# Second feed-forward of a two-block layer computed with seven block products for eight, in the slots of the first

## The diff under test

The second feed-forward takes the form of the first. Its first strip pair stays plain. The other ten pairs and the first two of the four output strips go through the six in-place slots, with 3 of 8 pairs of chunks in seven products (2 of 8 in the first of the ten) and 5 of 22 in the output pair; the last two output strips stay plain. Strip a is turned (turn_half) before the last chunk pair, strip b between its two halves. ScalarE copies both turned banks to memory (ab_copy), between its hi chunks, and scales the sums into stg and stg2; the taps of the convolution read the copy and write in place where the result belongs, on VectorE in two parts set between lo chunks; gelu and the product are made in place too. For the last strip the taps lie at chunk pairs 7 and 11 of the output pair. ef4 has four sums for ef's three, so that the raw activations stay for the last two output strips. The diff, cut to its core:

```diff
+D_S2 = (5, 9, 13, 16, 19)
+D_RUNS = (D_S, D_S2)
+PLACES = ((1, 0, 3, 5, 2, 4), (0, 1, 2, 4, 3, 5))
 F_FIRST = 1
...
-            ("o2", 4, KD, 0), ("ffn2", 2 * FT, KD, FT), ("down2", 4, KF, 0)]
+            ("o2", 4, KD, 0), ("ffn2", 2 * F_FIRST, KD, FT), ("down2", 2, KF, 0)]
...
-            couple("ffn2", w_f2, w_f2, 0, DFF, KD, FT)
-            plain("down2", w_fo2, 0, KF, 2)
+            couple("ffn2", w_f2, w_f2, 0, DFF, KD, F_FIRST)
+            for p in run_c:
+                pair_chunks(p)
+            n = Count(PH["down2"][0])
+            for c in range(RING):
+                slot = (n.start + c) % RING
+                sp.wait_ge(f_used, last_in(slot // 2, 1))
+                sp.dma_start(raw[:, slot, :, :], w_fo2[:, CK * c:CK * c + CK, 2 * W:3 * W]).then_inc(raw_in[slot], 16)
+            for c in range(RING, KF // CK):
+                load(n, c, w_fo2[:, CK * c:CK * c + CK, 2 * W:3 * W])
+            tile(n, KF // CK, w_fo2, 3 * W, KF)
...
+                turned_out = p.i - F_FIRST if p.wide else FT
                 if p.no and name == "p1":
                     pe.wait_ge(p1_out, p.no)
+                    if p.run and turned_out:
+                        pe.wait_ge(a_in, turned_out)
                 if p.no and name == "q7":
                     pe.wait_ge(x_ok, p.no)
                 if p.no and name == "q5":
                     pe.wait_ge(y_ok, p.no)
-                    pe.wait_ge(ff_out, p.no if p.stage == "ffn" else n_ffn + 1)
+                    if turned_out:
+                        pe.wait_ge(b_in if p.run else ff_out, turned_out)
                 return True
...
+            def plain_pair(p, k, begun, between=None):
 
                 end = k == p.nk - 1
                 for h, names in enumerate((("c11", "c21"), ("c12", "c22"))):
+                    if h and between:
+                        between(p)
                     c = p.chunk(k, h)
-                    outs = ((c11, c21), (c12, c22))[h]
+                    outs = results_of(p)[h]
                     pe.wait_ge(f_lo, c + 1)
...
-            def turn_both(k, a_read):
-                pe.wait_ge(staged, k)
-                pe.wait_ge(acc_free[PH["ffn2"][1] % 2], a_read)
-                for pair, src in ((0, stg), (1, stg2)):
-                    for kb in range(4):
-                        for t in range(TT):
-                            last = nc.tensor.transpose(mis[pair][:, kb, t * P:(t + 1) * P],
-                                                       src[:, t, kb * P:(kb + 1) * P], ident[:, :])
-                last.then_inc(turned, 1)
+            def turn_half(m, pair):
+                pe.wait_ge(staged, stages(i6 + m) - 1 + pair)
+                src, done = ((stg, a_turned), (stg2, b_turned))[pair]
+                for kb in range(4):
+                    for t in range(TT):
+                        last = nc.tensor.transpose(mis[pair][:, kb, t * P:(t + 1) * P],
+                                                   src[:, t, kb * P:(kb + 1) * P], ident[:, :])
+                last.then_inc(done, 1)
+
+            def turn_b(p):
+                pe.wait_ge(y_ok, p.no + 1)
+                turn_half(p.i - 1, 1)
 
...
-            with pe.Fori(1, FT) as i:
-                n = Count(n0, i, 2 * per)
-                tile(n, 0, KD, xb, tiles_of(t0, i, 2), t0 % 2,
-                     hook={4: lambda: turn_both(i * 2 + (stages(i6) - 2), i * 2 + (t0 - t0 % 2))})
-                tile(n, per, KD, xb, tiles_of(t0 + 1, i, 2), (t0 + 1) % 2)
-            even = t0 - t0 % 2 + 2 * FT
+            for p in run_c:
+                begun = set()
+                for k in range(p.nk):
+                    between = None
+                    if p.wide and k == p.nk - 1:
+                        pe.wait_ge(x_ok, p.no + 1)
+                        turn_half(p.i - 1, 0)
+                        between = turn_b
+                    if p is e0 and k == 2:
+                        pe.wait_ge(a_in, FT - 1)
+                        turn_half(FT - 1, 0)
+                        pe.wait_ge(b_in, FT - 1)
+                        turn_half(FT - 1, 1)
+                    if p is e0 and k % 2 == 0:
+                        pe.wait_ge(side, i6 + k // 2 + 1)
+                    if k in p.forms:
+                        strassen(p, k, begun)
+                    else:
+                        plain_pair(p, k, begun, between)
             n0, t0, _, per = PH["down2"]
-            tile(Count(n0), 0, KF, ff, tiles_of(t0), t0 % 2, sides=i6,
-                 hook={4: lambda: turn_both(stages(i6 + FT - 1), even)})
-            tile(Count(n0), per, KF, ff, tiles_of(t0 + 1), (t0 + 1) % 2)
-            tile(Count(n0), 2 * per, KF, ff, tiles_of(t0 + 2), (t0 + 2) % 2)
-            by_token(Count(n0), 3 * per, KF, ff, tiles_of(t0 + 3), (t0 + 3) % 2, per - RING, half_done=down2_half)
+            pe.wait_ge(tile_sum, 4 * (e0.no + 1) - 2)
+            tile(Count(n0), 0, KF, [ff_hi, ff_lo], tiles_of(t0), t0 % 2)
+            pe.wait_ge(tile_sum, 4 * (e0.no + 1))
+            by_token(Count(n0), per, KF, [ff_hi, ff_lo], tiles_of(t0 + 1), (t0 + 1) % 2, per - RING,
+                     half_done=down2_half)
...
+            def scaled(p):
+
+                act.wait_ge(tile_sum, 4 * (p.no + 1))
+                for src, dst in zip(sums_of(p), (stg, stg2)):
+                    for t in range(TT):
+                        last = nc.scalar.activation(dst[:, t, :], src[:, t, :], ACT.Copy, scale=rs_x3[:, t:t + 1])
+                    last.then_inc(staged, 1)
+
+            def ab_copy(m):
+                act.wait_ge(a_turned, m + 1)
+                for src, dst, done, ready in ((mis[0], a_sb, a_in, a_turned), (mis[1], b_sb, b_in, b_turned)):
+                    act.wait_ge(ready, m + 1)
+                    act.wait_ge(ff_out, FT + m)
+                    for half in range(2):
+                        last = nc.scalar.activation(dst[:, 2 * half:2 * half + 2, :], src[:, 2 * half:2 * half + 2, :],
+                                                    ACT.Copy)
+                    last.then_inc(done, 1)
+
+            def tap(m):
+                act.wait_ge(a_in, m + 1)
+                for q in range(4):
+                    kb = 4 * m + q
+                    last = nc.scalar.activation(ff_raw[:, kb, :], a_sb[:, q, :], ACT.Identity,
+                                                bias=vec[:, V_CB + kb:V_CB + kb + 1],
+                                                scale=vec[:, V_CW + 2 * KF + kb:V_CW + 2 * KF + kb + 1])
+                last.then_inc(conv_tap, 1)
+
+            def gelu(m):
+                act.wait_ge(conv_ok, m + 1)
+                x = ff_raw[:, 4 * m:4 * m + 4, :]
+                nc.scalar.activation(x, x, ACT.Gelu_apprx_tanh).then_inc(gelu_ok, 1)
+
+            first_chunks(run_c[0])
+            f_hi_of(run_c[0], 1, 1)
+            f_hi_of(run_c[0], 2, 0)
+            for p in run_c[:n_ffn]:
+                f_hi_of(p, 2, 1)
+                if p.i > F_FIRST:
+                    tap(p.i - 2)
+                    scaled(run_c[p.i - F_FIRST - 1])
+                f_hi_of(p, 3, 0)
+                f_hi_of(p, 3, 1)
+                f_hi_of(p, 4, 0)
+                t_hi_of(p, 3)
+                f_hi_of(p, 4, 1)
+                if p.i > F_FIRST:
+                    gelu(p.i - 2)
+                f_hi_of(p, 5, 0)
+                f_hi_of(p, 5, 1)
+                f_hi_of(p, 6, 0)
+                t_hi_of(p, 5)
+                for k, h in ((6, 1), (7, 0), (7, 1)):
+                    f_hi_of(p, k, h)
+
+                p1_copy(p)
+                after = run_c[p.i - F_FIRST + 1]
+                if after is e0:
+                    ff_split_hi(0, 1)
+                    ff_split_hi(1, 1)
+                f_hi_of(after, 0, 0)
+                f_hi_of(after, 0, 1)
+                ab_copy(p.i - 1)
+                if 0 in after.forms:
+                    t_hi_of(after, 0)
+                f_hi_of(after, 1, 0)
+                f_hi_of(after, 1, 1)
+                f_hi_of(after, 2, 0)
+
...
+            def taps(m, shift):
+                dve.wait_ge(conv_tap, m + 1)
+                for q in range(4):
+                    kb = 4 * m + q
+                    x = ff_raw[:, kb, shift:T]
+                    last = V.scalar_tensor_tensor(x, a_sb[:, q, 0:T - shift],
+                                                  vec[:, V_CW + (2 - shift) * KF + kb:V_CW + (2 - shift) * KF + kb + 1],
+                                                  x, ALU.mult, ALU.add)
+                    if shift == 1:
+                        chain.mark(last)
+                if shift == 2:
                     last.then_inc(conv_ok, 1)
-                if c == 10:
-                    dve.wait_ge(gelu_ok, item + (1 - i6))
-                    V.tensor_tensor(conv[:, :, :], turned_a[:, :, :], mis[1][:, :, :], ALU.mult).then_inc(prod_ok, 1)
-                if c == 13:
-                    dve.wait_ge(hi_side, item + 1)
```

(304 more changed lines are left out.)

169 lines of the change are left out of this document (86 added, 83 removed).

## The computation

```python
D_MODEL, SEQ, D_FF_2, CONV_W = 2048, 256, 5632, 3

def conv_ffn(h, w_ffn_in, conv_w, conv_b, w_ffn_out):
    S = h.shape[1]
    up = h @ w_ffn_in                       # 256x2048 @ 2048x11264
    a, b = up[..., :D_FF_2], up[..., D_FF_2:]
    a_pad = jnp.pad(a, ((0, 0), (CONV_W - 1, 0), (0, 0)))
    a = (conv_w[0] * a_pad[:, 0:S] + conv_w[1] * a_pad[:, 1:S + 1]
         + conv_w[2] * a_pad[:, 2:S + 2] + conv_b)
    return (jax.nn.gelu(a, approximate=True) * b) @ w_ffn_out   # 256x5632 @ 5632x2048

# end of second_block; first_block ends in h + (silu(hn @ w_gate) * (hn @ w_up)) @ w_down
x = x + rmsnorm_2(m, attn_post_norm[l])
h = rmsnorm_2(x, ffn_pre_norm[l])
f = conv_ffn(h, w_ffn_in[l], conv_w[l], conv_b[l], w_ffn_out[l])
x = x + rmsnorm_2(f, ffn_post_norm[l])
```

## The kernel as it stood

| | before |
|---|---|
| median of 3 runs | 2480.72 us |
| time of the profiled execution | 2480.57 us |
| its span | 2478.8 us |
| PE busy | 2453.5 us (99%), 11289 instructions |
| DVE busy | 1616.1 us (65%) |
| ACT busy | 1306.2 us (53%) |
| PE's share of the chain that ended last | 96% |
| DMA moved | 459.82 MB, mean 186 GB/s |
| granted TensorE clock | 0.999 |

### Profiler output for the unedited kernel

The page is one execution under the profiler, slowest core; times in us unless marked ns, Lnnn a source line. Parts: engine busy times, 40 slices in busy tenths (PEclk is TensorE's granted clock), DMA queues, the critical chain, the costliest instruction groups (busy, mean ns, idle before and its releaser), DMA issues.

```text
span 2478.8 us, 29936 instructions
## 1 busy us (share of the span) xinstructions
PE 2453.5 (99%) x11289; PEld 2035.5 (82%) x11289; DVE 1616.1 (65%) x2011; ACT 1306.2 (53%) x1628; POOL 49.5 (2%) x96
## 2 busy tenths in 40 slices
PE   9999999999999999999999999999999999999998
PEld 7888888888888888888888778877888888888887
DVE  6455544665788989889777687565565555655444
ACT  6446555445555555556455554564554554544443
POOL 1000110000000000000003000000000000000000
PEclk9999999999999999999999999999999999999999
DMA  7655545556666666656656445565566566666654
GB/s 232 195 172 160 174 151 166 196 189 197 194 195 204 194 199 201 195 186 211 203 202 202 136 143 170 153 194 179 177 192 189 170 196 186 176 195 204 194 189 159
DMA packets 239565, 459.82 MB, mean 186 GB/s; under 512 B 16614, under 2 KB 18832, under 8 KB 239072
## 3 DMA queue, kind: packets, MB, share of 16 engines
q1 hardware_dynamic: 237744, 452.65, 58.9%
q0 software_dynamic: 1680, 5.69, 0.7%
q10 hardware_dynamic: 32, 0.01, 0.0%
HBM read 456.19 MB, written 2.10 MB: 185 GB/s over the span
## 4 chain that ended last, share of the span: by engine, by line
PE 96%; DVE 1%; ACT 1%; issue 1%; DMA 0%; SPq 0%; DVEq 0%; ACTq 0%
PE acc L654 20%; PE acc L656 20%; PE acc L655 20%; PE acc L953 7%; PE acc L955 7%; PE acc L954 7%; PE mis L953 2%; PE mis L954 2%; PE mis L955 1%; PE acc L675 1%; PE acc L674 1%; PE acc L673 1%; PE mis L627 1%; PE mis L1208 1%; PE mis L752 1%
## 5 line engine op out<-in xcount | busy, mean ns | idle before, releaser
L1841 DVE TENSOR_TENSOR lo<-raw,hi 128x1024 fp32r<-128x1024 f32 (+1 forms) x609 | 736.1, 1220 | 592.4 <-ACT hi L1246 589.3
L1246 ACT ACTIVATE hi<-raw 128x1024 fp32r<-128x1024 f32 (+1 forms) x609 | 631.3, 1054 | 484.6 <-PE acc L656 431.5
L654 PE MATMUL acc<-hi,xb_hi 128*128 128x512 f32 x1248 | 492.9, 395 | 4.2 <-DVE lo L1841 4.2
L656 PE MATMUL acc<-hi,xb_lo 128*128 128x512 f32 x1248 | 487.0, 390 | 0.0
L655 PE MATMUL acc<-lo,xb_hi 128*128 128x512 f32 x1248 | 486.4, 390 | 0.0
L1506 ACT ACTIVATE wf<-wf_raw 128x1024 fp32r<-128x1024 f32 x248 | 260.5, 1059 | 296.5 <-DVE wf_raw L2198 105.0
L2210 DVE TENSOR_TENSOR wf<-wf_raw,wf 128x1024 fp32r<-128x1024 f32 x248 | 292.8, 1220 | 34.6 <-ACT wf L1506 33.2
L654 PEld LDWEIGHTS acc<-hi,xb_hi 128*128 128x128 f32 x1248 | 234.7, 188 | 57.3 <-DVE lo L1841 9.4
L654 PE MATMUL acc<-hi,xa_hi 128*128 128x512 f32 (+1 forms) x704 | 274.9, 391 | 4.0 <-DVE lo L1841 2.4
L656 PEld LDWEIGHTS acc<-hi,xb_lo 128*128 128x128 f32 x1248 | 234.5, 188 | 49.4
L655 PEld LDWEIGHTS acc<-lo,xb_hi 128*128 128x128 f32 x1248 | 234.9, 188 | 47.5
(11 more groups left out here) (463 smaller groups left out, 3156.4 us busy)
## 6 DMA issues: line engine op xcount, KB each, us to landing
raw<-in_w_in SPq DMA_DIRECT2D x216, 512.0 KB, 4.1
raw<-in_w_ffn_in SPq DMA_DIRECT2D x176, 512.0 KB, 4.3
wf_raw<-in_w_down SPq DMA_DIRECT2D x88, 512.0 KB, 3.7
raw<-in_w_ffn_out SPq DMA_DIRECT2D x88, 512.0 KB, 4.7
wf_raw<-in_w_gate SPq DMA_DIRECT2D x80, 512.0 KB, 3.8
wf_raw<-in_w_up SPq DMA_DIRECT2D x80, 512.0 KB, 4.2
raw<-in_w_out SPq DMA_DIRECT2D x32, 512.0 KB, 4.1
raw<-in_w_o SPq DMA_DIRECT2D x32, 512.0 KB, 4.4
```

Source lines behind the costliest of these rows:

```text
L654: nc.tensor.matmul(o, xh, wh, start=kb == 0, stop=False)
L656: last = nc.tensor.matmul(o, xl, wh, start=False, stop=kb == k - 1)
L1246: nc.scalar.activation(hi[:, slot, :, 0:width], raw[:, slot, :, 0:width], ACT.Copy)\
L1841: V.tensor_tensor(lo[:, slot, :, 0:width], raw[:, slot, :, 0:width], hi[:, slot, :, 0:width].bitcast(F32), ALU.subtract).then_inc(lo_ready, 1)
```

## Measured

The kernel needs nearly the same time, 0.14% less.

| | before | after |
|---|---|---|
| median | 2479.74 us | 2476.45 us |
| runs | 20 | 20 |
| time of the profiled execution | 2480.57 us | 2476.84 us |

The ratio is 0.9986 with a 95% interval of 0.9979 to 0.9992: a gain of 3.3 us (0.14%), small but clear of the noise. The forecast was 2460.0 us with a range of 2457.0 to 2467.5 us.

A forecast was written before the change was run, and what follows sets the result against it. The prediction took TensorE to bound the kernel: 2480.7 us less 23.1 us for removed matmuls plus 3 us for waits gives 2460.6 us, with the likeliest case put at 2460.0 us and a range of 2457.0 to 2467.5 us.

The forecast's parts named there:

- TensorE bounds the kernel: Second feed-forward: TensorE is busy for the whole stretch read, while VectorE has 46.72 of 80 us.
- 102 matmuls at a spacing of 0.2267 us: Second feed-forward: one product of eight goes from 34 pairs of chunks, three matmuls each, saving 23.1 us.
- VectorE would be nearly full but keep up: Second feed-forward, per strip pair: VectorE at 41 of 42.5 us, still keeping up on average.
- 3.5 were forecast: VectorE's added work per pair: taps 3.8 us plus product 1.2 us, less 1.5 us for two gating operations.
- the first feed-forward, with the same form and TensorE full: Support from the first feed-forward: there TensorE stays full with VectorE at 70.66 of 80 us.
- the allowance for waits: A few tenths of a microsecond in each of ten pairs, one more at seams into slots and back: 3 us.
- The way to a slower kernel that the prediction named: VectorE's chain outgrows the pair by 3 us, stalling TensorE in each of ten pairs: 2490 us; chance of slower 0.03.

## Review

### Why the prediction was wrong

The main cause: ScalarE's instruction order puts the copy of turned strip b ahead of the rounding of the next pair's sums of weights, and b is turned on TensorE only between the halves of the last chunk pair. ScalarE idles 2.48 us for it and VectorE then 3.65 us for ScalarE, and TensorE loses 2.0 us in each of nine strip pairs, about 18 us; the forecast missed by 16.5 us. With only these two instructions of ScalarE exchanged the kernel took 2458.97 us, and with b turned together with a it took 2458.17 us, against 2476.45 us for the change as it was.

- That TensorE bounds the kernel and that 102 matmuls at a spacing of 0.2267 us (18 in 4.08 us before the change), 23.1 us in all, leave its path was right. 102 fewer were counted, and once the wait is gone the pair is shorter by 45.30 - 43.28 = 2.02 us, where nine matmuls make 2.04, and the whole kernel faster than before by 21.1 to 21.9 us.
- That VectorE would be nearly full but keep up was right, though it has more room than the forecast 41 us of work in 42.5. By the windows view, from the turning of strip a in one pair to that in the next, it is busy 37.4 to 37.7 us in the first feed-forward and 40.2 to 40.4 us in the second with ScalarE's order exchanged: about 2.8 us more, where 3.5 were forecast. And that pair is 43.3 us long, since two strips are turned in it and not one. With the taps left out, 5.65 us less work in 80 us, the kernel took 2476.64 us: no gain. At its busiest, 75.48 of 80 us with ScalarE's order exchanged, it still kept TensorE full.
- That the first feed-forward, with the same form and TensorE full, shows that the second will be full too was the faulty support. There only one strip is turned, ahead of the last chunk pair, and the sums are rounded before the turned bank is copied; here two banks are copied, the second turned later, and both before the rounding of the sums. The analogy held for the amount of work and not for the order. Timeline of ScalarE and TensorE in the first feed-forward of the kernel before, the rounding (L1513) ahead of the copy of the one turned bank (L1526):

```profile
905.50 1.47 ACT L1513 ACTIVATE tf<-tf_raw 128x1536 fp32r<-128x1536 f32 x1
906.87 1.06 ACT L1526 ACTIVATE ff_raw<-mis 128x512 f32<-128x512 f32 x2
...
903.29 1.04 PE L627 MATMUL mis<-ident,stg 128*128 128x128 f32 x8
```

- The step that failed is the allowance for waits: a few tenths of a microsecond in each of ten pairs and one more at the seams, 3 us in all. The prediction named the kind of mechanism, a wait for ScalarE or for a load in that order of work that reaches TensorE, but gave it a size from no wait in particular. It measured 2.0 us in each of nine pairs, 18 us. It could have been worked out from the diff and the durations. Behind the last transpose of b come the copy (1.09 us), the rounding (1.47 us) and the low part of the sums (1.75 us), 4.3 us in a row, against 18 matmuls or 4.1 us until TensorE needs them; with the low part of the next chunk (1.22 us) and `finish`, the two additions that read out strip a's accumulators (0.68 us each), 6.9 us against 24 matmuls or 5.4 us; with `finish_up`, the same for strip b (1.28 us), 8.2 us against 27 matmuls or 6.1 us. That is 2.1 us late at the last of the three, and the pairs lost 2.0. (The trace has this chain from 2000.34 to 2008.12 us, 7.8 us, as successive instructions overlap a little; it begins 0.28 us behind the first of the 27 matmuls, at 2000.06 us, which makes up for most of that.)
- The way to a slower kernel that the prediction named, gaps of 3 us in each pair at its first chunks, had the right place and the right order of size (2.0 us), but its cause, VectorE's chain of lo chunks, taps and waits for gelu outgrowing the pair, was not the one.

The Trainium skill, "PSUM — Partial Sum Buffer", section "Engine vs sequencer instructions", calls the queues of ScalarE and VectorE strict FIFO. The trace agrees: with the sums ready at 1996.78 us and ScalarE free from 1997.9 us on, it stood 2.48 us before the copy of b and did not take the rounding that came behind it.

The gain of 21.1 us with ScalarE's order exchanged is 2.0 us short of 23.1, and that of 21.9 us with b turned together 1.2 us short. In the profiles the stretch from the last transposes ahead of the second feed-forward to the last matmul takes 728.85 us before the change (1742.04 to 2470.89 us), 706.59 us with the order exchanged (1741.25 to 2447.84 us) and 706.10 us with b turned together (1742.66 to 2448.76 us), so 22.3 and 22.8 us less. Of the remainder, 0.9 and 0.4 us lie in this stretch, about 0.25 us of it at the seam into the slots, where with the order exchanged a matmul starts at 1779.03 us, 0.37 us behind the one before it and 0.34 us ahead of the next. No run isolates the rest.

### What to carry to other kernels

When a stage is moved into the form of another one, compare the order on each in-order engine instruction by instruction, above all where an instruction waits for something that TensorE produces late: whatever stands behind it inherits the wait, and free time on average says nothing about it. Work for the next stage's first products goes ahead of an eviction that can't start yet. A gap that returns once per period and exactly cancels a saving is found by the period between two landmarks, and by asking what the engine that ended it had itself waited for.

### What the runs showed of the hardware

A gap on TensorE costs more than its idle time in the profile. In the kernel after, the three gaps of a pair (before the first product with the sums of weights, before the next one into strip a's accumulators and before the next one into strip b's) show 0.22 + 0.66 + 0.22 = 1.10 us idle, but by starts they cost 2.0 us: the last matmul ahead of a gap counts as busy for its 0.39 us though the next could have started after 0.2267 us, and the first one behind it takes 0.51 us, with 0.34 us to its successor (starts at 2004.04, 2004.64 and 2004.98 us around the first gap). PE's busy time fell by only 2453.5 - 2439.9 = 13.6 us for 102 matmuls, and by 2453.5 - 2430.9 = 22.6 us with the gaps gone (page of the kernel with ScalarE's order exchanged):

```profile
PE 2430.9 (99%) x11187; PEld 2015.4 (82%) x11187; DVE 1804.2 (73%) x2292; ACT 1370.6 (56%) x1726; POOL 48.4 (2%) x96
```

The Trainium skill, "TensorE: Matmul & The Clock Gate", section "Step-by-step: what each phase is for", says that in a stream the drain of one matmul hides behind the fill of the next and that an isolated one can't hide it. The trace shows 0.2267 us between starts inside a stream and 0.34 us behind a gap; whether the drain makes this difference, no run here shows.

ScalarE loads its function tables far less often after the change. Groups of ScalarE by line from 1750 to 2345 us, kernel before, then kernel after:

```profile
L1246 ACT ACT_TABLE_LOAD x10 | 12.8, 1283 | 0.2
L1786 ACT ACT_TABLE_LOAD x10 | 12.8, 1283 | 0.2
```

```profile
L1891 ACT ACT_TABLE_LOAD x1 | 1.3, 1283 | 0.0
```

In the loop of before, each of the ten turns loaded a table twice, at a rounding of a chunk at its start (L1246) and ahead of gelu (L1786), 25.6 us of ScalarE; the eleventh gelu, behind the loop, needed no load. With the pairs written out one load is left for all the gelus. ScalarE did not bound the time in either kernel, so this bought nothing here, and no run isolates what makes the difference.
